# Reordering transposes, a row product and the first FFN group in a hybrid encoder block

**Trace summary.** The page is one execution under the profiler, slowest core; times in us unless marked ns, Lnnn a source line. Parts: engine busy times, 40 slices in busy tenths (PEclk is TensorE's granted clock), DMA queues, the critical chain, the costliest instruction groups (busy, mean ns, idle before and its releaser), DMA issues.

```text
span 285.0 us, 4209 instructions; the slowest of 8 cores (277.2 to 285.0 us)
## 1 busy us (share of the span) xinstructions
PE 265.1 (93%) x1666; PEld 228.7 (80%) x1666; DVE 182.0 (64%) x307; ACT 143.0 (50%) x224; POOL 38.8 (14%) x48
## 2 busy tenths in 40 slices
PE   6799999699999995997999999979999999999991
PEld 6588887499977874785889999868898898988980
DVE  0665405556999999942410177758797886987833
ACT  2666354852325626457551356372752915718632
POOL 0001007391080000000000011030030030200300
PEclk9999999999999997999999999999999999999999
DMA  5996999978422404012259899999999999670401
GB/s 97 277 257 211 219 273 287 354 281 335 129 72 57 141 29 144 9 67 74 74 156 274 305 276 283 336 335 346 346 324 344 329 327 310 248 264 0 149 1 74
DMA packets 19955, 59.94 MB, mean 210 GB/s; under 512 B 2016, under 2 KB 5472, under 8 KB 19296
## 3 DMA queue, kind: packets, MB, share of 16 engines
q1 hardware_dynamic: 19792, 59.67, 66.1%
q10 hardware_dynamic: 144, 0.01, 0.0%
HBM read 59.15 MB, written 0.52 MB: 209 GB/s over the span
## 4 chain that ended last, share of the span: by engine, by line
PE 67%; DMA 19%; SPq 6%; ACT 4%; DVE 2%; issue 1%; ACTq 0%; DVEq 0%
PE psum L486 35%; PE psum L718 10%; DMA down_raw_b<-in_down_w 8%; DMA x_raw<-in_xT 7%; PE psum L548 7%; SPq L307 6%; DMA xn_b<-in_xn 5%; PE psum L647 3%; PE psum L606 3%; PE psum L580 3%; PE psum L686 2%; PE psum L492 1%; PE psum L749 1%; DVE x_lo L1029 1%; ACT take L866 1%
## 5 line engine op out<-in xcount | busy, mean ns | idle before, releaser
L1161 DVE TENSOR_TENSOR val_lo<-val_raw,val_hi 128x1024 fp32r<-128x1024 f32 (+1 forms) x24 | 25.8, 1136 | 28.1 <-ACT val_hi L954 28.1
L718 PE MATMUL psum<-x1g,gate_w 128*128 128x130 f32 x352 | 40.8, 275 | 0.0
L718 PEld LDWEIGHTS psum<-x1g,gate_w 128*128 128x128 f32 x352 | 40.0, 191 | 0.0
L492 PE MATMUL psum<-x_hi,w_hi 128*128 128x512 f32 x64 | 25.5, 405 | 3.0 <-ACT x_hi L813 2.1
L486 PE MATMUL psum<-w_hi,x_hi 128*128 128x512 f32 x64 | 25.8, 403 | 0.0
L486 PE MATMUL psum<-w_hi,x_lo 128*128 128x512 f32 x64 | 25.0, 391 | 0.0
L492 PE MATMUL psum<-x_hi,w_lo 128*128 128x512 f32 x64 | 25.0, 390 | 0.0
L492 PE MATMUL psum<-x_lo,w_hi 128*128 128x512 f32 x64 | 24.9, 389 | 0.0
L486 PE MATMUL psum<-w_lo,x_hi 128*128 128x512 f32 x64 | 24.9, 389 | 0.0
L475 POOL TENSOR_TENSOR down_lo<-down_raw_b,down_hi 128x1024 fp32r<-128x1024 f32 x5 | 12.4, 2471 | 82.6 <-ACT down_hi L978 82.6
L1135 DVE TENSOR_TENSOR_SCAN keep<-keep 128x1024 f32<-128x1024 f32 (+1 forms) x9 | 20.3, 2254 | 2.8 <-ACT keep L867 2.7
(11 more groups left out here) (162 smaller groups left out, 516.5 us busy)
## 6 DMA issues: line engine op xcount, KB each, us to landing
gate_w<-in_gate_w SPq DMA_DIRECT2D x22, 512.0 KB, 16.2
val_raw<-in_val_w SPq DMA_DIRECT2D x5, 2048.0 KB, 15.8
down_raw_a<-in_down_w SPq DMA_DIRECT2D x12, 512.0 KB, 10.5
own_w<-in_own_w SPq DMA_DIRECT2D x10, 512.0 KB, 14.9
down_raw_b<-in_down_w SPq DMA_DIRECT2D x10, 512.0 KB, 11.5
x_raw<-in_xT SPq DMA_DIRECT2D x16, 256.0 KB, 8.7
wout<-in_wout SPq DMA_DIRECT2D x6, 512.0 KB, 13.3
wk_raw<-in_wk SPq DMA_DIRECT2D x8, 256.0 KB, 9.1
```

Source lines behind the costliest of these rows:

```text
L492: return mm(bank[PAIRS * h + c].rearrange("p (t n) -> p t n", n=P), (w_hi, w_lo)[a][:, k, c * P:(c + 1) * P], (x_hi, x_lo)[b][:, HT * h:HT ...
L718: ins = mm(bank[4 + m % 2][:, i * 256:i * 256 + EXT], gate_w[:, (f + i) % TT, k, :], x1g[:, k, :], start=(k == 0 and i == 0), stop=(k == K ...
L1161: tt(val_lo[:, k, 0:n], val_raw[:, g % 2, k, 0:n], val_hi[:, k, 0:n].bitcast(F32), ALU.subtract).then_inc(s["val_low"], 1)
```

**Starting point.**

| | before |
|---|---|
| time, median of 3 runs | 285.37 us (285.36 to 286.66) |
| profiled execution, its time | 287.1 us |
| its span, slowest core (all cores) | 285.0 us (277.2 to 285.0) |
| TensorE (PE) busy | 265.1 us, 93% |
| VectorE (DVE) busy | 182.0 us, 64% |
| ScalarE (ACT) busy | 143.0 us, 50% |
| GpSimd (POOL) busy | 38.8 us, 14% |
| granted TensorE clock, all cores | 0.985 to 0.996 |

**Computes.**

```python
h = rmsnorm(x, norm1_g[l])
proj = h @ w_in[l]
c_a, c_g, p_in, q, k, v = jnp.split(proj, split_at, axis=-1)
y_conv = conformer_conv(c_a, c_g, ...)      # GLU, causal depthwise conv 31, LayerNorm, swish, pointwise
y_pool = multiscale_pool(p_in, pool_w[l], pool_scale[l])
# attention, for each block of queries:
#   z = q k^T * scale;  a = sigmoid(z) * prod over later keys of (1 - sigmoid(z));  y = a v
y_attn = stick_breaking_attention(heads(q), heads(k), heads(v))
mix = jnp.concatenate([y_conv, y_pool, y_attn], axis=-1)
x = x + mix @ w_out[l]
h2 = rmsnorm(x, norm2_g[l])
val, gate = jnp.split(h2 @ ffn_up[l], 2, axis=-1)
gate = jax.nn.gelu(causal_dwconv(gate, ffn_dw_w[l], ffn_dw_b[l]), approximate=False)
x = x + (val * gate) @ ffn_down[l]
return rmsnorm(x, final_g)
```

**Patch.** Three parts. On TensorE, transposes 1, 3, 5 and 7 are issued in the middle of value tiles 3, 4, 5 and 6 instead of behind them (5: behind the halo scores), and ScalarE's copies and squeezes are put in an order to match. The second half's row product moves from inside the last key tile (bank 0) to ahead of own tile 2 (bank 2); own tiles 2 and 3 swap banks, and ScalarE rounds the first value weights between the last keys. In the FFN, the down weights of group 0 are split inside the loop, as those of the later groups are, instead of ahead of it.

```diff
+ROW_OWN, ROW_BANK = 2, 2
+        def own_bank(j):
+            return {ROW_OWN: ROW_BANK + 1, ROW_OWN + 1: ROW_BANK}.get(j, j % 8)
...
                     if c == PAIRS - 2 and k == ROW_STEP:
                         rstd_rows(0, 7)
-                    elif c == PAIRS - 1 and k == ROW_STEP:
-                        pe.wait_ge(s["k_read"], 1)
-                        rstd_rows(1, 0)
                 ins.then_inc(s["k_ready"], 1)
...
-                if j == 0:
+                if j == ROW_OWN:
+                    pe.wait_ge(s["k_read"], ROW_BANK + 1)
+                    rstd_rows(1, ROW_BANK)
+                elif j == ROW_OWN + 1:
                     pe.wait_ge(s["row_read"], 2)
                 if j < 8:
-                    pe.wait_ge(s["k_read"], j + 1)
+                    pe.wait_ge(s["k_read"], own_bank(j) + 1)
...
             scores(2)
-            values(3)
-            transposes(1)
+            values(3, lambda: transposes(1))
             transposes(2)
             scores(3)
-            values(4)
-            transposes(3)
+            values(4, lambda: transposes(3))
             transposes(4)
-            values(5)
+            values(5, lambda: transposes(5))
             pool_maps(0)
             halo_scores()
-            transposes(5)
             transposes(6)
             pe.wait_ge(s["conv_ready"], 2)
             channel_sums("LN_SUM", lambda i: acc[:, i, 0, :])
-            values(6)
+            values(6, lambda: transposes(7))
             pool_maps(1)
-            transposes(7)
...
                 A(k_hi[:, c, cols], kT[:, c, cols], ACT.Copy).then_inc(s["k_high"], 1)
-            for k in range(KT, 2 * KT):
+                if b > PAIRS:
+                    w_high(KT + b - PAIRS - 1)
+            for k in range(KT + PAIRS - 1, 2 * KT):
                 w_high(k)
...
             squeeze(4)
+            transposed_out(1)
             squeeze(5)
             values_out(3)
-            transposed_out(1)
             transposed_out(2)
             squeeze(6)
-            values_out(4)
             transposed_out(3)
             squeeze(7)
+            values_out(4)
             transposed_out(4)
+            transposed_out(5)
             values_out(5)
             mix_out("POOL0", 2, scale=vcol("pool_scale", 0))
             squeeze(8)
-            transposed_out(5)
             transposed_out(6)
...
+            transposed_out(7)
             values_out(6)
             mix_out("POOL1", 3, scale=vcol("pool_scale", 1))
-            transposed_out(7)
...
-            down_high(0)
             for g in range(NG):
...
-                if 0 < g < NG - 1:
+                if g < NG - 1:
                     down_high(g)
...
             row_scale(1)
-            keys_out(1, 0)
+            keys_out(1, ROW_BANK)
...
-            down_low(0)
             pairs_done = 0
             for g in range(NG):
                 n = len(group_tiles(g))
                 if g + 1 < NG:
                     val_low(g + 1)
-                if 0 < g < NG - 1:
+                if g < NG - 1:
                     down_low(g)
```

More of the change, by code:

```diff
@@ L547, in _ @@
                 for k in range(KT):
-                    ins = mm(bank[j % 8][:, 0:TAIL - t0], own_w[:, j % OWN_SLOTS, k, :], xog[:, k, t0:],
+                    ins = mm(bank[own_bank(j)][:, 0:TAIL - t0], own_w[:, j % OWN_SLOTS, k, :], xog[:, k, t0:],
                              start=(k == 0), stop=(k == KT - 1))
@@ L1097, in own_out @@
                 dve.wait_ge(s["own_ready"], j + 1)
-                tt(dst, bank[j % 8][:, 0:n], rstd_row[:, S - n:], ALU.mult).then_inc(s["own_read"], 1)
+                tt(dst, bank[own_bank(j)][:, 0:n], rstd_row[:, S - n:], ALU.mult).then_inc(s["own_read"], 1)
             own_dst = ([(sig[:, i, :], TAIL) for i in range(2)] + [(conv_u[:, i, :], TAIL) for i in range(2)]
```

**Predicted.** The prediction took TensorE, working 93% of the span, to bound the kernel. It summed 285.4 - 5.0 - 2.0 + 0.5 as 277.9 us, then forecast 278.9 us for another slowest core, range 276.0 to 283.0 us.

**Effect.** New time over old: 0.9891, so faster.

| | before | changed |
|---|---|---|
| time, median | 285.37 us (285.36 to 286.66) | 282.81 us (282.42 to 283.37) |
| ratio | 1 | 0.9891, 95% interval 0.9871 to 0.9912 |
| profiled execution, its time | 287.1 us | 282.8 us |
| its span, slowest core (all cores) | 285.0 us (277.2 to 285.0) | 280.8 us (277.0 to 280.8) |
| TensorE / VectorE / ScalarE busy | 265.1 / 182.0 / 143.0 us | 265.3 / 183.6 / 142.1 us |

The change makes the kernel 1.1% faster by the ratio (3.1 us; the medians lie 2.6 apart), where 2.3% was forecast. Core 0 was the slowest before, core 2 is after; the rows of after are core 2's unless another is named.

The account below looks back on a forecast made before the run.

Parts of the forecast that it names:

- Transposes: TensorE's transposes moved into the middle of value tiles: 5.2 us of waits for ScalarE's copies go, 5.0 us counted as gain.
- Row product: Behind two own tiles: value-weight subtractions start 1 to 1.5 us later, value tiles perhaps 0.5; loss of 0.5 us.
- First FFN group: With the down weights' split behind gelu and value rows, TensorE's wait for value rows goes: 2.0 us gained.
- The slowest core: Another core, with smaller waits, can be the slowest: the forecast goes from 277.9 to 278.9 us.

**Why the prediction was partly wrong.**

The direction was right; the size was not: 278.9 us was forecast, 282.8 came, just inside the wide end of its range of 276 to 283 us but less than half the forecast gain.

**Main cause of the measured outcome.** Of the three parts one gains and two lose. With the moved transposes alone the kernel took 278.34 us, 2.2% (6.3 us) less than before. The row product behind two own tiles and the new order of the first FFN group took about half of that back, the row product the larger share.

**The sum.** The forecast's terms were 5.0 us gained by the transposes, 2.0 by the FFN group and 0.5 lost by the row product, and they were added up wrongly: 285.4 - 5.0 - 2.0 + 0.5 is 278.9, not 277.9 us. With the 1.0 us that was to be added for other cores, the forecast by its own terms is 279.9.

**Transposes: right, and a little too small.** The forecast counted 5.0 us of 5.2 us of waits for ScalarE's copies. The stage from the first value tile to the first weighted values fell from 69.8 to 63.5 us on the median core. The waits gave 4.6 us, since a new one of 0.6 us for a copied value tile goes against the 5.2. The other 1.7 us came from the granted clock, which had fallen to 0.54 behind the longest wait (3.23 us) and now stays at 1.00; on the one core whose clock had not fallen behind it the stage gained 4.7 us. The Trainium skill, TensorE: Matmul & The Clock Gate, section "What's actually happening", has two clock levels, 1.2 and 2.4 GHz, and the lower one behind idleness; 0.54 right behind an idle stretch agrees. The forecast's sum had no term for the clock.

**Row product: the step that failed.** The step was "VectorE starts the subtractions 1 to 1.5 us late, so the value tiles start perhaps 0.5 us later". On core 0, from which it was read, the subtractions started only 0.2 us later (61.54 for 61.32 us), since the keys ended 4.6 us earlier there, and yet they ended 1.5 later and the value tiles started 1.2 later; on the median core the value tiles started 2.9 us later (78.2 for 75.3). Two things were missed. First, the loads are issued from one list in order, and a held value-weight load kept the own weights behind it back as well: on the slowest core nothing was issued from 57.0 to 64.1 us, and the queues moved 5 GB/s in 4.4 us of that, against 186 before. Second, the late product was set against an earlier end of the keys, but on the four cores that had not waited for the diagonal the keys ended at most 1.8 us earlier. The own stage grew from 19.7 to 25.3 us on the median core, while the keys ended only 2.1 us earlier; of the 5.9 us on the slowest core 0.9 are the product, 2.7 waits for own weights and 1.6 a wait for the last subtraction. With this part taken back the kernel took 279.6 us (ratio 0.983 against 0.9891, so 1.7 us by the ratios and 3.2 by the medians, which come from different comparisons); with the product directly behind the keys, and all else as changed, 279.3 us and an own stage of 20.0. So it is the place of the product, two own tiles (4.3 us) late, that costs. With the load of an own tile put ahead of the held one the waits for own weights were gone, but the own stage fell only to 24.2 us, the wait for the last subtraction grew to 2.9 to 4.1 us, and the kernel took 283.0: the late subtractions cost most, the order of the list about 1 us.

**First FFN group: wrong sign.** The step was "the 2.0 us go; the down products come some 10 us later, time enough for the split". The wait of 2.0 us for value rows stood on one core of the profiled execution, whose last transfer landed late; on the seven other cores it did not exist, and whether it came in other executions no trace shows. In the changed kernel that core still waits 0.6 us for value rows. And the time was not enough: with the split behind the value split, VectorE's third down subtraction runs beside GpSimd's and took 3.43 us, and TensorE waits 1.0 us for the first inner product, on all eight cores of the changed kernel. The last stage takes 107.3 us in place of 106.1. With transposes alone the kernel is 1.3 us faster than with this part beside them (278.34 against 279.6); the intervals of these two overlap, so it is the stage that shows the loss.

**The slowest core.** The waits were read from one core and taken for the kernel's. In the profile of before the wait for the diagonal stood on four cores (1.4 to 3.1 us), which were the four slowest. On them the value tiles start between 0.3 us earlier and 2.9 later than before, on the other four 3.1 to 5.4 us later. The forecast meant to allow 1.0 us for a slowest core with smaller waits, not for value tiles that start 3 us and more later on every core without the wait.

**What to carry to other kernels.**

Before a product is moved behind other work, follow what its reader holds back, and then what stands behind that in every in-order list, the list of loads too: one held load kept loads back that nothing else held. Read a wait on all cores before counting it, since one core's wait may be one late transfer. And look at the clock behind a long wait of TensorE, on every core, before counting the wait by its own length alone.

**What the runs showed of the hardware.**

TensorE's granted clock fell behind single waits of 3.23 us (to 0.54 over the next 3 us) and 4.1 us (0.50, then 0.61), and not behind 4.3 us in pieces of 0.95, 1.75 and 1.61 us with own tiles between them. With one more own load issued ahead of the held one, such pieces became one wait of 2.9 to 4.1 us on every core, and the time stayed at 283.0 us. The length of a wait alone did not decide it: behind the same wait of 3.24 us in the kernel before, the clock fell on seven cores and stayed at 1.00 on core 3, and in the changed kernel a wait of 2.50 us on core 7 was followed by 0.50, one of 2.33 on core 4 by 1.00. Why is open.

Where VectorE and GpSimd subtracted 128x1024 tiles at once, one of the two was slowed by about as long as the other still ran, and which one differed by core: 3.43 and 2.48 us on one, 1.22 and 3.64 on another, though GpSimd's began 0.14 to 0.15 us earlier on both. That alone decided whether TensorE waited 1.0 us.
